# Head of a two-block transformer reordered by use, and 28 slabs of token products taken as 512-column row blocks

**Trace summary.** How to read it: one execution, slowest core, us unless ns; L and a number is a source line. 1 busy time by engine, 2 the same in 40 slices (tenths; PEclk the granted TensorE clock), 3 DMA queues, 4 the chain that set the end, 5 groups by cost and what they waited for, 6 DMA issues and landing times.

```text
span 1049.9 us, 17776 instructions
## 1 busy us (share of the span) xinstructions
PE 1021.4 (97%) x7455; PEld 951.0 (91%) x7455; DVE 683.2 (65%) x1018; ACT 587.2 (56%) x880; POOL 38.0 (4%) x49
## 2 busy tenths in 40 slices
PE   5999999989999999999999999999999989999998
PEld 5999988989999999899999979998999978888886
DVE  3865667556555455864575665656555679989992
ACT  4645476645344334653585545675435558777870
POOL 5002000000000000000000001100000000000000
PEclk9999999998999999999999999999999989999999
DMA  9785443456565565555454334553555919999981
GB/s 287 213 264 138 131 151 106 135 174 204 181 199 186 178 198 186 177 172 161 146 157 140 120 122 121 160 167 122 174 188 188 317 57 313 364 358 366 366 316 41
DMA packets 181677, 203.25 MB, mean 194 GB/s; under 512 B 11287, under 2 KB 171646, under 8 KB 181598
## 3 DMA queue, kind: packets, MB, share of 16 engines
q1 hardware_dynamic: 171312, 195.63, 57.8%
q10 hardware_dynamic: 8958, 3.57, 1.5%
q0 software_dynamic: 1328, 2.92, 0.9%
HBM read 200.51 MB, written 2.63 MB: 193 GB/s over the span
## 4 chain that ended last, share of the span: by engine, by line
PE 97%; DVE 1%; DMA 1%; ACT 0%; SPq 0%; issue 0%; POOL 0%; ACTq 0%
PE bank L592 82%; PE bank L701 2%; PE bank L749 1%; PE bank L739 1%; PE bank L2843 1%; PE bank L2910 1%; PE bank L2444 1%; PE bank L2528 1%; DMA rows<-in_pe_cmp 1%; PE bank L2583 1%; PE bank L2545 1%; PE bank L2745 0%; PE bank L2750 0%; PE bank L2883 0%; PE bank L763 0%; PE bank L647 0%
## 5 line engine op out<-in xcount | busy, mean ns | idle before, releaser
L568 DVE TENSOR_TENSOR w_lo<-ring,w_hi 128x1024 fp32r<-128x1024 f32 (+1 forms) x304 | 425.7, 1436 | 186.1 <-ACT w_hi L560 184.8
L560 ACT ACTIVATE w_hi<-ring 128x1024 fp32r<-128x1024 f32 (+1 forms) x304 | 359.5, 1225 | 149.0 <-PE bank L592 101.3
L592 PE MATMUL bank<-xT_hi,w_hi 128*128 128x256 f32 x896 | 255.9, 286 | 0.0
L592 PE MATMUL bank<-xT_hi,w_lo 128*128 128x256 f32 x896 | 252.9, 282 | 0.0
L592 PE MATMUL bank<-xT_lo,w_hi 128*128 128x256 f32 x896 | 252.8, 282 | 0.0
L592 PEld LDWEIGHTS bank<-xT_hi,w_hi 128*128 128x128 f32 x896 | 170.3, 190 | 3.1 <-issue 2.4
L592 PEld LDWEIGHTS bank<-xT_lo,w_hi 128*128 128x128 f32 x896 | 170.4, 190 | 0.6 <-issue 0.2
L592 PEld LDWEIGHTS bank<-xT_hi,w_lo 128*128 128x128 f32 x896 | 170.1, 190 | 0.0
L592 PE MATMUL bank<-w_hi,xT_hi 128*128 128x256 f32 x368 | 104.4, 284 | 0.0
L592 PE MATMUL bank<-w_lo,xT_hi 128*128 128x256 f32 x368 | 102.8, 279 | 0.0
L592 PE MATMUL bank<-w_hi,xT_lo 128*128 128x256 f32 x368 | 102.7, 279 | 0.0
(11 more groups left out here) (514 smaller groups left out, 1887.0 us busy)
## 6 DMA issues: line engine op xcount, KB each, us to landing
ring<-in_w_in SPq DMA_DIRECT2D x55, 1024.0 KB, 5.3
ring<-in_w_down SPq DMA_DIRECT2D x31, 1024.0 KB, 7.2
ring<-in_w_gate SPq DMA_DIRECT2D x40, 512.0 KB, 5.6
ring<-in_w_up SPq DMA_DIRECT2D x40, 512.0 KB, 7.3
ring<-in_w_gate SPq DMA_DIRECT2D x11, 1024.0 KB, 5.4
ring<-in_w_up SPq DMA_DIRECT2D x11, 1024.0 KB, 5.4
ring<-in_w_out SPq DMA_DIRECT2D x8, 1024.0 KB, 5.2
ring<-in_w_mem_kv SPq DMA_DIRECT2D x8, 1024.0 KB, 5.8
```

The costliest lines, as they stand in the source:

```text
L560: act.activation(HIGHS[HI_SLOT[s]][:, k, :], RAWS[SLOT[s]][:, k, :], ACT.Copy).then_inc(w_hi_ready, 1)
L568: vec.tensor_tensor(LOWS[SLOT[s]][:, k, :], RAWS[SLOT[s]][:, k, :], HIGHS[HI_SLOT[s]][:, k, :].bitcast(F32), ALU.subtract).then_inc(w_lo_r ...
L592: ins = pe.matmul(dst, a, b, start=(start and j + m == 0), stop=(stop and j == len(pairs) - 1 and m == 2), **kw)
```

**Old kernel.**

| | before |
|---|---|
| median time of three runs | 1050.96 us |
| the profiled execution's own time / its span | 1051.17 us / 1049.9 us |
| TensorE matmul busy | 1021.4 us (97% of the span) |
| VectorE busy / ScalarE busy | 683.2 us (65%) / 587.2 us (56%) |
| share of TensorE in the chain that ended last | 97% |
| first matmul of any kind / first slab matmul | 12.38 us / 16.32 us |
| mean granted TensorE clock | 0.992 |

**Computes.**

```python
# first block
u = rms_norm(h, g_norm_mix[l])
proj = jnp.einsum('btd,de->bte', u, w_in[l]) + b_in[l]
mq, mk, mv, mo, mi, mf, nq, nkv, ngate, merge = split_columns(proj, IN_SIZES)   # mv, mo: slabs "vo"
...
# second block
h = _rmsnorm(x, g_mix[l])
(gq, gk, gv, gg, ga, dq, dk, dv, iq, ik, iw, mq, gates) = _split_in(h @ w_in[l])  # slabs "gvg", "dq", "mq"
mem_h = _rmsnorm(mem, g_mem[l])
kv = (mem_h @ w_kv).reshape(B, M, 2, MEM_HEADS, MEM_HEAD_DIM)                     # slabs "memkv"
```

**Modification.** The change has two parts that do not need each other.

Head. The gain of the first norm is loaded ahead of everything else on its queue into a tile of its own and turned by its own small transpose. Slab 0 is loaded in two halves. Most small loads move from ScalarE's queue and the front of GpSimd's to SyncE's behind slabs 0 and 1, or wait until slabs have been used. ScalarE runs a one-element Square first. The sums of squares and the scaling are shared between ScalarE and VectorE, the turned tiles go to six banks, and slab 0's product takes both column halves at each of the eight steps k, as each k's low part is there.

Wide slabs. The 28 slabs of `vo`, `memkv`, `mq`, `gvg` and `dq` are loaded in pairs that cover the same 512 columns: the first of a pair holds rows 0 to 511 of the matrix, the second rows 512 to 1023. Each matmul moves 512 columns. A pair fills two whole banks, one for each 128 tokens, the first slab with steps k = 0 to 3 and the second with k = 4 to 7; both banks are evicted in the second slab or behind it, as 128x512 tiles. The second tile of a pair's first slab must wait for the eviction of the slab before it.

```diff
-        load_slab(0, weights("w_in", C_MQ, SW))
+        load(rows_mix[:, :], vector_rows(dram["g_norm_mix"][0]), "mix")
+        first = weights("w_in", C_MQ, SW)
+        load(RAWS[0][:, 0:KT // 2, :], first[:, 0:KT // 2, :], "first")
+        sp.dma_start(RAWS[0][:, KT // 2:, :], first[:, KT // 2:, :]).then_inc(slab_loaded[0], 16)
...
+        load_slab(1, weights("w_in", C_MQ + SW, SW))
+        load(small1[:, :, 0:8], weights("w_in", C_MI, 8), "small")
...
+        load_slab(2, weights("w_in", C_MQ + 2 * SW, SW))
...
+                if name in WIDE:
+                    load_slab(SLAB[name] + j, wide_weights(matrix, c, j), a=2)
...
         norm_root(pool, "mix")
...
+        pool.wait_ge(slab_used, 1)
         load(b_vo[:, :], b_in[C_MV:C_MI].partition_broadcast(P), "broadcast2")
...
+        pool.wait_ge(slab_used, SLAB["qk"] + 3)
         for j in range(2):
             load(w_cmp1[:, j, :, :], dram["w_cmp1"][0, j].rearrange("(n p) h -> p n h", p=P), "cmp")
...
         load(ident[:, :], dram["c_ident"], "ident")
-        load(small1[:, :, 0:8], weights("w_in", C_MI, 8), "small")
...
-        norm_square(act, "mix", x, (loads["x"], 16))
...
-        high(act, 1)
-        norm_gain(act, "mix", "g_mix", xT_hi)
+        act.wait_ge(*setup_pool.done("ones"))
+        act.activation(xn[:, 0, 0:1], ones[:, 0:1], ACT.Square).then_inc(*norm_act.did("table"))
+        act.wait_ge(*norm_act.done("table"))
+        act.wait_ge(loads["x"], 16)
+        act.activation(xn[:, 0, :], x[:, 0, :], ACT.Square, accum_out=ss[:, 0:1])\
+           .then_inc(*norm_act.did("square", "mix", 0))
+        act.wait_ge(loads["first"], 16)
+        act.activation(HIGHS[0][:, 0:KT // 2, :], RAWS[0][:, 0:KT // 2, :], ACT.Copy).then_inc(w_hi_ready, 1)
...
+        for t in range(TT):
+            act.activation(xn[:, t, D // 2:], x[:, t, D // 2:], ACT.Copy, scale=ss[:, 2 + t:3 + t])\
+               .then_inc(*norm_act.did("scale", "mix", t))
...
-        norm_scale(vec, "mix", x)
+        vec.wait_ge(loads["x"], 16)
+        vec.tensor_tensor_reduce(xn[:, 1, :], x[:, 1, :], x[:, 1, :], 1.0, 0.0, ALU.mult, ALU.add, ss[:, 1:2])\
+           .then_inc(*norm_vec.did("squared", "mix"))
...
+        for t in range(TT):
+            ts_(xn[:, t, 0:D // 2], x[:, t, 0:D // 2], ss[:, 2 + t:3 + t], None, ALU.mult)\
+                .then_inc(*norm_vec.did("scale", "mix", t))
...
-        columns(0)
-        norm_turn(pe, "mix")
-        x_parts = (xT_hi, xT_lo)
-        slabs(pe, "qk", slab_rows, x_parts, 0, 1, parted(pe, "mix"))
+        for k in range(KT):
+            if k == KT // 2:
+                second_half(pe, 0)
+            pe.wait_ge(*norm_vec.done("low", "mix", k))
+            for n in range(2):
+                ins = product(pe, half(0, n), [([w[:, k, n * P:(n + 1) * P] for w in w_parts(0)], [v[:, k, :] for v in x_parts])],
+                              k + n == 0, k == KT - 1, skip_group_check=True)
+        ins.then_inc(slab_used, 1)
+        pe.wait_ge(*setup_vec.done("cols_mix"))
+        columns(0)
...
+    def wide_weights(name, c, j):
+
+        k = KT // 2 * (j % 2)
+        return weights(name, c + j // 2 * 2 * SW, 2 * SW)[:, k:k + KT // 2, :]
...
+    def slab_wide(pe, s, operand, ready=None):
+
+        for t in range(TT):
+            if t and not SECOND[s] and BANKED[s] + 1 >= 2:
+                pe.wait_ge(bank_read[tokens_bank(s, t)], 2 * ((BANKED[s] + 1) // 2))
+            for i in range(KT // 2):
+                k = i + KT // 2 * SECOND[s]
+                if ready and t == 0:
+                    ready(k)
+                if t == 0 and i == KT // 4:
+                    second_half(pe, s)
+                ins = product(pe, bank[tokens_bank(s, t)][:, :],
+                              [([v[:, k, t * P:(t + 1) * P] for v in operand],
+                                [w.rearrange("p (k a) c -> p k (a c)", a=2)[:, i, :] for w in w_parts(s)])],
+                              k == 0, k == KT - 1, skip_group_check=True)
+            if SECOND[s] and t == 0:
+                ins.then_inc(*wide_pe.did(s))
+        return ins
...
-        slabs(pe, "memkv", slab_tokens, mem_parts, 4, 8)
+        slabs(pe, "memkv", slab_wide, mem_parts, 4, 8)
```

More of the change, by code:

```diff
@@ L187, in program @@
     VECTORS = [
-        [("b_qk", 8), ("b_nq", 4), ("b_merge", 16), ("b_kv", 4), ("g_mix", 8), ("conv", 32),
+        [("b_qk", 8), ("b_nq", 4), ("b_merge", 16), ("b_kv", 4), ("conv", 32),
          ("g_head", 4), ("g_ffn", 8), ("pe", 32)],
@@ L207, in program @@
     strip = place(0, "strip", [P, NH, T])
+    rows_mix = place(0, "rows_mix", [KT, P])
     mixT_hi = place(0, "mixT_hi", [P, KT, T], F32R)
@@ L248, in one @@
         return sb(name, shape, dtype, into=first_ctx)
+    cols_mix = one("cols_mix", [P, KT])
     rel = one("rel", [BUCKETS + 1, NH])
@@ L410, in program @@
     ikw = narrow[:, :, GRANK:]
-    loads = {n: sem("load_" + n) for n in ("x", "ident", "const", "rows", "rows2", "broadcast", "rel", "small", "cmp", "broadcast2", "rev", "copies", "strip", "twice", "mem", "second",
+    loads = {n: sem("load_" + n) for n in ("x", "mix", "first", "ident", "const", "rows", "rows2", "broadcast", "rel", "small", "cmp", "broadcast2", "rev", "copies", "strip", "twice", "mem", "second",
                                           "narrow", "router", "g_fin")}
@@ L421, in program @@
     norm_pe, norm_vec, norm_act, norm_pool = (count("norm_" + e) for e in ("pe", "vec", "act", "pool"))
+    wide_pe = count("wide_pe")
     in1_pe, in1_vec, in1_act = (count("in1_" + e) for e in ("pe", "vec", "act"))
@@ L501, in kv_weights @@
             [weights("w_in", C_KV, SW)]
+    WIDE = ("vo", "memkv", "mq", "gvg", "dq")
+    SECOND = {SLAB[name] + j: j % 2 for name, _, _, n in STREAM if name in WIDE for j in range(n)}
+    def wide_weights(name, c, j):
+        k = KT // 2 * (j % 2)
+        return weights(name, c + j // 2 * 2 * SW, 2 * SW)[:, k:k + KT // 2, :]
     BANKED = {}
@@ L511, in half, with tokens_bank, tile_read @@
         return bank[BANKED[s] % 2][:, n * T:(n + 1) * T]
+    def tokens_bank(s, t):
+        return (BANKED[s] - SECOND[s] + t) % 2
+    def tile_read(s, t):
+        return bank_read[tokens_bank(s, t)], 2
     def half_read(s):
@@ L624, in slab_tokens, with tile_out @@
         return ins
+    def slab_wide(pe, s, operand, ready=None):
[15 more added lines that the diff above has]
+        return ins
+    def tile_out(eng, s, t):
+        if t:
+            eng.wait_ge(slab_used, s + 1)
+        else:
+            eng.wait_ge(*wide_pe.done(s))
+        return bank[tokens_bank(s, t)]
     def slabs(pe, name, kind, operand, start=0, end=4, ready=None):
@@ L717, in turned_lo, with mix_turned @@
                .then_inc(*norm_vec.did("low", name, k))
+    MIX_BANK = (1, 3, 4, 5, 6, 6, 7, 7)
+    MIX_WITH = [max(i for i in range(KT) if MIX_BANK[i] == MIX_BANK[k]) for k in range(KT)]
+    def mix_turned(k):
+        at = T if k and MIX_BANK[k] == MIX_BANK[k - 1] else 0
+        return bank[MIX_BANK[k]][:, at:at + T]
     def parted(pe, name):
@@ L1004, in load_units, with load @@
                 load_slab(first + down_at(name, e), down(e), n=2)
-        load_slab(0, weights("w_in", C_MQ, SW))
+        def load(dst, src, name):
+            sp.dma_start(dst, src).then_inc(loads[name], 16)
+        load(rows_mix[:, :], vector_rows(dram["g_norm_mix"][0]), "mix")
+        first = weights("w_in", C_MQ, SW)
+        load(RAWS[0][:, 0:KT // 2, :], first[:, 0:KT // 2, :], "first")
+        sp.dma_start(RAWS[0][:, KT // 2:, :], first[:, KT // 2:, :]).then_inc(slab_loaded[0], 16)
         b_in = dram["b_in"][0]
-        row_load(sp, "g_mix", vector_rows(dram["g_norm_mix"][0]))
         row_load(sp, "b_qk", vector_rows(b_in[C_MQ:C_MV]))
@@ L1019, in _ @@
         row_load(sp, "pe", dram["pe_cmp"][0].rearrange("j (n l) d -> (j n) (l d)", l=2))
+        load_slab(1, weights("w_in", C_MQ + SW, SW))
+        load(small1[:, :, 0:8], weights("w_in", C_MI, 8), "small")
+        load(small1[:, :, 8:32], weights("w_in", C_NGATE, 3 * NH), "small")
+        load(oh_rev[:, :], dram["c_oh_rev"], "rel")
+        load(rel[0:BUCKETS, :], dram["rel_bias"], "rel")
+        load(rel[BUCKETS:BUCKETS + 1, :], dram["c_neg"], "rel")
+        load_slab(2, weights("w_in", C_MQ + 2 * SW, SW))
+        for dst, name in ((tri, "c_tri"), (mask_after, "c_mask_after"), (mask_before, "c_mask_before")):
+            load(dst[:, :], dram[name], "const")
         for name, matrix, c, n in STREAM:
@@ L1055, in _ @@
                     sp.dma_start(strip[:, :, :], src).then_inc(loads["strip"], 16)
-                if SLAB[name] + j:
+                if name in WIDE:
+                    load_slab(SLAB[name] + j, wide_weights(matrix, c, j), a=2)
+                elif SLAB[name] + j > 2:
                     load_slab(SLAB[name] + j, kv_weights(j) if name == "kv" else weights(matrix, c + j * SW, SW))
@@ L1084, in _ @@
             row_load(pool, "g_ik", dram["idx_k_norm_2"], lo, lo + IDIM)
```

(138 more changed lines are left out.)

**After the run.** New time over old: 0.9971, so close to no change.

The changed kernel takes 1047.93 us (median of 13 runs, 1046.72 to 1050.16) against 1051.16 us for the kernel before beside it (13 runs, 1050.28 to 1052.26): a ratio of 0.9971 with a 95% interval of 0.9962 to 0.9979. It is faster by 3 us; 10 us were forecast, and the time lies above the range.

A forecast was written before the change was run, and what follows sets the result against it. The prediction took TensorE to bound the kernel, at 97% of the chain that ended last. From 1051 us it took 6.5 (wide slabs) and 4.5 (head) and added 1 (new waits): 1041 us, range 1036.5 to 1045 us.

The forecast's parts named there:

- The rate of wide matmuls: In 28 wide slabs, each of 672 narrow matmul pairs loses 0.007 to 0.016 us when widened, together about 6.5 us.
- The prediction's own rows: Profile rows: 256-column matmuls take 0.121 us in memkv, 0.117 us in gvg; a 512-column one starts 0.227 us after its neighbour.
- The new waits: At wide pairs, the earlier slab must be evicted after about 2.7 us; this mostly holds, costing 1 us.
- The contrary case of the prediction: ScalarE and VectorE late at 14 pairs, each waiting 1.4 us: 20 us lost against 11 gained, 1060 us; slower had chance 0.03.
- The head: At the kernel's start, earlier squares, shared scaling and slab 0 following the low parts save 4.5 us.
- The turns: In the head, the turns of the tokens start near 9.4 instead of 12.82 us.
- Slab 0 was to end 5 us earlier: In the head, slab 0's product follows the low parts k by k, ending some 5 us before 22.7 us.

**Why the prediction was wrong.**

The forecast was 1041 us: 6.5 us from the wide slabs, 4.5 us from the head, 1 us of new waits. Measured were 1047.93 us, 3.2 us less than before. The direction was right, the bounding engine (TensorE, 97% of the chain before) too; two terms of the sum were not, and the clock had none.

**The main cause: the 20 wide slabs that work on xT bring nothing, and the first pair among them makes TensorE wait for a bank, which costs 2 us, nearly half of what the head wins.** With the head alone, all slabs narrow, the kernel took 1045.87 us against 1050.57 us, 4.7 us where the whole change gives 3.2 (the intervals of the two ratios overlap, 0.9947 to 0.9976 and 0.9962 to 0.9979); the wide slabs alone made no difference (ratio 0.9996, 0.9984 to 1.0008). Estimated for an equal mean granted clock of 0.992 (one straight line for each kernel through all runs that have a clock), the head alone takes 1047.3 us and the whole change 1047.7: the 28 wide slabs together bring nothing, since the 2.5 us that eight of them win are lost again, 2 us of it at the wait. With only those eight wide it is 1045.3 us.

- *The rate of wide matmuls.* The step that failed: 0.227 us for 512 columns, read from the expert stage, was taken for all 672 pairs of narrow matmuls, which gave 2.7 us for memkv and 3.8 us for the other 20 slabs. (By its own rows the latter would have been 3.1 us, 480 x 0.0065; it took 0.008 us a pair.) For memkv the rate holds: four slabs took 22.05 instead of 23.30 us, eight 2.5 us less. The other 20 work on the token tile xT, and there 512 columns take 0.233 us, twice 0.117: from 499 to 833 us, where 16 of them lie, TensorE gained 0.2 us. The rate hangs on where the operand lies. With the tiles of xT moved by 32 bytes, and a tile of 32 bytes to make room, the wide pair of gvg took 0.227 us a matmul, like the other token tiles. The prediction's own rows had the sign in them: narrow matmuls took 0.121 us with the memory's tokens and 0.117 us with xT, so the fixed cost that widening saves was smaller there, and a rate from a third tile could not be carried over. The part of a matmul's time that does not grow with the columns is 13 ns for the tokens of the memory (2 x 0.120 - 0.227) and about nothing for xT. The Trainium skill, "TensorE: Matmul & The Clock Gate", section "Back-to-back issue gap", gives N/2.4 + 2.5 ns for an isolated matmul of N columns at the higher clock; an estimate by it is 215.8 ns for 512 columns and 109.2 for 256. The trace does not agree for the stream measured here, in which each matmul has a weight load of its own: 227 and 120 ns with the tokens of the memory, 233 and 117 ns with xT.
- *The new waits.* 1 us was allowed for them, on the ground that ScalarE idles 3.21 us before an eviction in memkv. The bank that matters was not ScalarE's: VectorE evicts the last kv slab behind a split of weights for which it waits until 75.4 us. The trace of the kernel before had the sign in it: there this eviction was over 4.1 us behind its slab, and half a wide slab lasts 2.8 us. TensorE waited 1.94 us there in one trace of the changed kernel and 2.01 us in another. In the first its clock fell to 1.2 GHz right behind (granted 0.57 from 79 to 83 us), and the lead over the kernel before dropped from 4.66 to 0.92 us; in the second the clock held, and it dropped from 3.95 to 1.68 us. Both traces, and that of the kernel before, have a mean granted clock of 0.992: the first merely has at 79 us the stretch that the others have before 32 us. With this eviction moved ahead of the split the wait is gone, the lead at 98 us is 4.66 us, and the kernel took 1045.97 us. So a single one of the 14 pairs of slabs cost about 2 us; no other pair shows a new wait in either trace. The contrary case of the prediction, 14 pairs that wait 1.4 us each, named the right mechanism at 14 places where one had it.
- *The head.* 4.5 us were forecast, and alone it gave 4.7 us (1050.57 to 1045.87 us; 3.9 us by the estimate for an equal clock), with TensorE 4.38 us ahead from 46 to 98 us. The turns started at 9.20 us, forecast for 9.4. Slab 0 was to end 5 us earlier and ended 3.2 us earlier in the trace of the changed kernel; behind it, at 26 us, the six traces with the new head are 3.1 to 4.4 us ahead. Of the 4.66 us lead at 46 us in that trace 1.5 us came from slab 1, which took 5.87 us there and 7.40 us before, at half clock from 28 to 31 us; that part is not the head's.
- *Clock.* The prediction had no term for it. Part of a lead can be lost at half clock: with the late eviction moved ahead 7.53 us of lead at 833 us became 5.2 us at the end, with only the memkv slabs wide 6.15 became 3.5 us, both around the router, where the granted clock is at its lower level for longer than in the changed kernel. This also keeps the intervals of the times of these runs from parting. In the runs with a mean granted clock of 0.992 the kernel took 1051.2 us before (18 runs), 1047.6 us changed (16 runs) and 1045.9 us without the wait (2 runs).

What stays open: between 98 and 422 us the changed kernel loses another 0.9 us (0.4 us in the second trace). The traces show where, and no run isolated it. In the first products of w_out, at 214 us, TensorE has to wait for a low part of the tokens (mixT_lo) from VectorE, which costs 0.43 and 0.29 us; every trace with wide vo slabs loses 0.3 to 1.2 us there, that of the head alone nothing, but why that part comes late is not shown. By 246 us another 0.50 and 0.16 us are gone, behind a pause of TensorE of 4.41 us that all the kernels have: in the first trace TensorE is busy for 5.64 us between 236 and 243 us, at a granted clock of 0.54, where it was busy for 5.15 us before, so it does more of its work at half clock. Open too is why the stretches at half clock come where they do. The place in the tile map was tried at one distance of 32 bytes only, so the rule behind it is not known.

**What to carry to other kernels.**

Read a matmul rate from rows with the same operand tile, not only the same shape: here 512 columns took 0.227 us with one tile of tokens and 0.233 us with another, and only with the first did widening pay. When an output starts to fill its second bank after half the time, go through every eviction that must be over by then, on both engines, and what stands ahead of it in that engine's order. And when two changes are made together, a lead that the first wins can be spent at a wait that the second brings in: the wait here was 0.61 us with the old head and 1.94 to 2.01 us with the new one.

**What the runs showed of the hardware that was not expected.**

32 bytes of address change TensorE's rate: with the token tile xT in its old place 256 columns start every 0.117 to 0.118 us and 512 every 0.233 us; 32 bytes further it is 0.120 and 0.227 us, the figures of the other token tiles (0.119 to 0.120 and 0.227 us). The old place is the better one for narrow matmuls and the worse one for wide ones.

Runs of one kernel differ by what the clock does: between a mean granted clock of 0.995 and 0.992 the kernel before went from 1049.4 us (6 runs) to 1051.2 us (13 runs) on one chip. A gain of 3 us is near that; the starts of the same instructions in two traces, and runs with the same mean granted clock, told more than medians.
